# Seven-product pairs: two weight sums on GpSimd and two on VectorE, two buffers of product sums, root applied behind down

## The diff under test

GpSimd makes two of the four weight sums of a pair (s1 and s4), VectorE the other two (s2 and s3). The weights of a pair are split in five parts instead of four, the parts of the sums s3 and s4 by themselves. The product sums `ev` have two buffers, one for even and one for odd pairs; the order of the seven products is p1, p2, p6, p5, p7, p3, p4 (in the first pair of a layer p1, p5, p2, p6, p7, p3, p4) where it was p1, p5, p2, p6, p4, p3, p7. The step `corner`, the low row and the low parts of the hidden tile of a pair stand in the steps of the next pair. GpSimd no longer multiplies the gate by `rstd` a second time; instead VectorE multiplies the result of each down tile by it and then adds to x. The first two down tiles of a block are interleaved.

```diff
-PRODUCTS = ("p1", "p5", "p2", "p6", "p4", "p3", "p7")
-P_PART = {"p1": 0, "p2": 0, "p5": 1, "p6": 1, "p7": 2, "p3": 2, "p4": 3}
+P_PART = {"p1": 0, "p2": 0, "p5": 1, "p6": 1, "p7": 2, "p3": 3, "p4": 4}
+def product_slot(q, p):
+    if P_PART[p] == 1:
+        return 2 + ((p == "p5") == bool(q % 2))
+    return {"p1": 0, "p2": 1, "p7": 4, "p3": 5, "p4": 6}[p]
...
-                steps.extend([("prod", (q, 0)), ("part", (q, 2))])
-                if m == ms[0] and kind == "gate":
-                    steps.append(("part", (q, 3)))
-                steps.extend([("prod", (q, 1)), ("prod", (q, 2))])
-                if head:
-                    steps.extend([("norm_sum", 2), ("norm", 2)])
-                steps.extend([] if end else [("part", (q + 1, 0))])
-                steps.extend([("prod", (q, 3)), ("post", (q, 0)), ("first", q) if end else ("part", (q + 1, 1)), ("prod", (q, 4))])
-                steps.extend([] if end else [("part", (q + 1, 3))])
-                if kind == "up":
-                    steps.append(("gated", q - 1))
-                if not end:
-                    steps.append(("sum", (q + 1, 1)))
-                if not end and (m != ms[-1]):
-                    steps.append(("sum", (q + 2, 0)))
-                steps.extend([("prod", (q, 5)), ("prod", (q, 6)), ("post", (q, 1))])
+            rows = [("corner", q - 1), ("low_row", q - 1)] if q > first else []
+            behind = [("hid_lo", q - 1)] if q > first else []
+            if q == start:
+                steps.extend([("prod", (q, "p1")), ("prod", (q, "p5")), ("part", (q, 2)), ("prod", (q, "p2")), ("prod", (q, "p6")),
+                              ("norm_sum", 2), ("norm", 2), ("add_first", q)])
+            else:
+                ahead_1 = [("part", (q, 1))] if q > first else []
+                steps.extend([("prod", (q, "p1")), *rows, *ahead_1, ("part", (q, 2)), ("prod", (q, "p2")), ("prod", (q, "p6")), *behind,
+                              ("add_first", q), ("prod", (q, "p5"))])
+            steps.extend([("part", (q, 3)), *([("part", (n, 0))] if q < last else [("hi", d0), ("lo", d0)]), ("part", (q, 4)),
+                          ("prod", (q, "p7")), ("add_second", q), *([("sum", n)] if q < last else [("hi", d1), ("lo", d1)]),
+                          ("prod", (q, "p3")), ("high_row", q), ("prod", (q, "p4"))])
+        steps.extend([("corner", last), ("low_row", last), ("hid_lo", last), ("unit", (d0, 0, nk - 2)), ("unit", (d1, 0, nk - 2)),
+                      ("unit", (d0, nk - 2, nk)), ("unit", (d1, nk - 2, nk))])
...
+                    def copy_out(q):
+                        product_full(act, q, "p1")
+                        if q >= 2:
+                            act.wait_ge(high_in, q - 1)
+                        af(ev[:, q % 2, 1, :], psum[:, P_BANK["p1"], 0:HALF], ACT.Copy).then_inc(copied, 1)
+                    def finish_row(q, low):
+                        _, name, m, _ = pairs[q]
+                        k = (m + low) % HID
+                        if name == "gate":
+                            act.wait_ge(S.g_in, m + 1 + low)
+                            af(gated[:, low, :], gated[:, low, :], ACT.Silu).then_inc(S.g_act_s, 1)
+                        else:
+                            act.wait_ge(S.hid_in, m + 1 + low)
+                            af(halves(hid_hi[:, k, :]), row_of(low), ACT.Copy).then_inc(S.hid_hi_s, 1)
...
+                        elif kind == "prod" and j[1] == "p1":
+                            copy_out(j[0])
+                        elif kind in ("low_row", "high_row"):
+                            finish_row(j, int(kind == "low_row"))
...
+                    def add_up(q):
...
+                        v.tensor_tensor(sums[:, 1], a11, sums[:, s1_at(q)], ALU.subtract).then_inc(summed, 1)
+                        v.tensor_tensor(s3[:], a11, a21, ALU.subtract).then_inc(summed, 1)
...
+                        elif kind in DOWN:
...
+                            for h, (a, b) in enumerate(HALVES):
+                                last = v.tensor_tensor(ev[:, 0, 4 + h, :], proj[s][h][:, 0:HALF], rstd[:, a:b], ALU.mult)
+                                last.then_inc(slot_free[s], 1)
+                            tile_read(dve, l, kind, j)
+                            v.tensor_tensor(halves(xT[:, j, :]), halves(xT[:, j, :]), ev[:, 0, 4:6, :], ALU.add).then_inc(S.x_added, 1)
...
-                        elif kind == "gated":
-                            m = pairs[j][2]
-                            for i in range(2):
-                                pool.wait_ge(S.g_act_s, m + i + 1)
-                                nc.gpsimd.tensor_tensor(gated[:, i, :], gated[:, i, :], rstd[:], ALU.mult).then_inc(S.gated_s, 1)
+                                nc.gpsimd.tensor_tensor(sums[:, 1], sums[:, 1], a12, ALU.add).then_inc(s4_in, 1)
...
+                                nc.gpsimd.tensor_tensor(sums[:, s1_at(q)], a2[:, 0:KH, :], a2[:, KH:KT, :], ALU.add).then_inc(s1_in[q % 2], 1)
```

More of the change, by code:

```diff
@@ L235, in build_layer, with residual @@
                   ("stat", ("out", 0))])
-    def residual(kind, m0=0, before_pair=False):
+    def residual(kind, m0=0, pair_next=None):
         for m in range(m0, KT):
[L239 to L243, removed]
+            t = tile(kind, m)
+            more = {5: [("sum", pair_next)], 6: [("part", (pair_next, 0))], 7: [("part", (pair_next, 1))]}.get(m, [])
+            if pair_next is None:
+                more = []
+            if kind == "co":
+                steps.extend([t[0], ("stat", (kind, m - 1)), *more, *t[1:]])
+            else:
+                steps.extend(more + t)
+                if m and kind not in DOWN[:-1]:
+                    steps.append(("stat", (kind, m - 1)))
         if kind not in DOWN[:-1]:
@@ L275, in build_layer @@
     start = len(pairs)
-    steps.extend([("sum", (start, 0)), ("sum", (start, 1)), ("sum", (start + 1, 0))])
-    residual("co", 2, True)
+    residual("co", 2, start)
     for f in range(N_FF):
         ms = range(f * HID, min(FT, (f + 1) * HID), 2)
[L280 to L284, removed]
-                steps.extend([("prod", (q, 0)), ("part", (q, 2))])
-                if m == ms[0] and kind == "gate":
-                    steps.append(("part", (q, 3)))
-                steps.extend([("prod", (q, 1)), ("prod", (q, 2))])
-                if head:
-                    steps.extend([("norm_sum", 2), ("norm", 2)])
-                steps.extend([] if end else [("part", (q + 1, 0))])
-                steps.extend([("prod", (q, 3)), ("post", (q, 0)), ("first", q) if end else ("part", (q + 1, 1)), ("prod", (q, 4))])
-                steps.extend([] if end else [("part", (q + 1, 3))])
-                if kind == "up":
-                    steps.append(("gated", q - 1))
-                if not end:
-                    steps.append(("sum", (q + 1, 1)))
-                if not end and (m != ms[-1]):
-                    steps.append(("sum", (q + 2, 0)))
-                steps.extend([("prod", (q, 5)), ("prod", (q, 6)), ("post", (q, 1))])
-        if f < N_FF - 1:
-            steps.extend([("sum", (len(pairs), 0)), ("sum", (len(pairs), 1)), ("sum", (len(pairs) + 1, 0))])
-        residual(DOWN[f], 0, f < N_FF - 1)
@@ new lines, in build_layer @@
+        qs = [pair(kind, m) for m in ms for kind in ("gate", "up")]
+        first, last = qs[0], qs[-1]
+        nk = min(HID, FT - f * HID)
+        down = [tile(DOWN[f], m) for m in range(2)]
+        d0, d1 = (t[0][1][0] for t in down)
+        early.add(d0)
+        for q in qs:
+            n = q + 1
+            rows = [("corner", q - 1), ("low_row", q - 1)] if q > first else []
[10 more added lines that the diff above has]
+                          ("prod", (q, "p3")), ("high_row", q), ("prod", (q, "p4"))])
@@ L304, in build_layer @@
+        steps.extend([("corner", last), ("low_row", last), ("hid_lo", last), ("unit", (d0, 0, nk - 2)), ("unit", (d1, 0, nk - 2)),
+                      ("unit", (d0, nk - 2, nk)), ("unit", (d1, nk - 2, nk))])
+        if f == N_FF - 1:
+            steps.append(("stat", (DOWN[f], 0)))
+        residual(DOWN[f], 2, len(pairs) if f < N_FF - 1 else None)
     if l == DEPTH - 1:
@@ L361, in __init__ @@
                 elif kind == "prod":
-                    self.done["prod", (j[0], PRODUCTS[j[1]])] = len(self.done)
+                    self.done["prod", j] = len(self.done)
         self.layer_done = [self.done["unit", n - 1] + 1 for n in self.layer_units]
[L364 to L370, removed]
+        runs = [[]]
+        for n, u in enumerate(units):
+            if u["pair"] is None:
+                runs[-1].append(n)
+            elif runs[-1]:
+                runs.append([])
+        for n_run, run in enumerate(runs):
+            shift = (RING - 1 - (len(run) - 1)) % RING if run[-1] + 1 < len(units) else 0
+            for i, n in enumerate(run):
+                self.ring[n] = (i + (shift if n_run == 0 else min(shift, max(0, i - 2)))) % RING
         holder = {}
```

(134 more changed lines are left out.)

122 lines of the change are left out of this document (44 added, 78 removed).

## What the kernel has to compute

```python
xn = rmsnorm(x, g_ffn)
x = x + (jax.nn.silu(xn @ w_gate) * (xn @ w_up)) @ w_down
...
def rmsnorm(x, g):
    xf = x.astype(jnp.float32)
    y = xf * lax.rsqrt(jnp.mean(xf * xf, axis=-1, keepdims=True) + EPS)
    return (y * g.astype(jnp.float32)).astype(x.dtype)
```

## Baseline

| what | value |
|---|---|
| time, median of 3 runs | 1827.73 us (1827.64 to 1830.87) |
| the profiled execution's own time | 1830.89 us |
| its span | 1829.1 us |
| TensorE matmul busy | 1733.0 us, 95% |
| VectorE busy | 1188.5 us, 65% |
| ScalarE busy | 690.5 us, 38% |
| GpSimd busy | 390.9 us, 21% |
| mean granted TensorE clock | 0.99 |

### Its profile

How to read it: one execution, slowest core, us unless ns; L and a number is a source line. 1 busy time by engine, 2 the same in 40 slices (tenths; PEclk the granted TensorE clock), 3 DMA queues, 4 the chain that set the end, 5 groups by cost and what they waited for, 6 DMA issues and landing times.

```text
span 1829.1 us, 33788 instructions
## 1 busy us (share of the span) xinstructions
PE 1733.0 (95%) x13832; PEld 1643.5 (90%) x13832; DVE 1188.5 (65%) x2252; ACT 690.5 (38%) x1206; POOL 390.9 (21%) x242
## 2 busy tenths in 40 slices
PE   7999999999988999999999999999999899989996
PEld 7899889988888998998999988899878889989986
DVE  5675775544588658648666566745448784794774
ACT  4312454434463324333432133533345442332332
POOL 0100000000147156246010000000002561661540
PEclk9999999999999999999999999999999999999998
DMA  5322234224122232232332122342322222323231
GB/s 207 98 59 74 77 95 138 82 86 129 47 81 90 84 86 89 93 92 93 104 121 69 60 74 83 106 131 76 96 93 70 81 93 93 93 72 102 82 98 68
DMA packets 52497, 167.35 MB, mean 91 GB/s; under 512 B 6904, under 2 KB 9976, under 8 KB 51960
## 3 DMA queue, kind: packets, MB, share of 16 engines
q1 hardware_dynamic: 52344, 165.18, 28.9%
HBM read 153.97 MB, written 11.15 MB: 90 GB/s over the span
## 4 chain that ended last, share of the span: by engine, by line
PE 68%; DVE 17%; issue 8%; ACT 6%; DMA 0%; SPq 0%; ACTq 0%; DVEq 0%
PE psum L964 14%; PE psum L966 14%; PE psum L967 14%; PE psum L1004 4%; DVE w_lo L1510 4%; PE psum L1006 4%; PE psum L1005 4%; DVE a_lo L1510 3%; ACT w_hi L1271 3%; PE psum L1198 2%; PE psum L1214 2%; PE psum L1185 1%; DVE w_lo L1504 1%; DVE ev L1524 1%; PE psum L954 1%
## 5 line engine op out<-in xcount | busy, mean ns | idle before, releaser
L966 PE MATMUL psum<-xn_lo,w_hi 128*128 128x272 f32 x1376 | 372.1, 289 | 0.0
L967 PE MATMUL psum<-xn_hi,w_hi 128*128 128x272 f32 x1376 | 371.4, 289 | 0.0
L964 PE MATMUL psum<-xn_hi,w_lo 128*128 128x272 f32 x1376 | 295.4, 296 | 17.1 <-DVE w_lo L1478 10.6
L1969 POOL TENSOR_TENSOR sums<-raw 128x512 f32<-128x512 f32 x44 | 71.0, 1613 | 1057.5 <-DMA raw<-in_weights 980.6
L966 PEld LDWEIGHTS psum<-xn_lo,w_hi 128*128 128x128 f32 x1376 | 260.6, 189 | 0.0
L967 PEld LDWEIGHTS psum<-xn_hi,w_hi 128*128 128x128 f32 x1376 | 260.0, 189 | 0.0
L1004 PE MATMUL psum<-b_hi,w_lo 128*128 128x272 f32 x704 | 210.1, 298 | 44.0 <-DVE a_lo L1510 29.4
L1504 DVE TENSOR_TENSOR w_lo<-raw,w_hi 128x1024 fp32r<-128x1024 f32 (+1 forms) x181 | 219.5, 1214 | 37.9 <-ACT w_hi L1260 36.8
L964 PEld LDWEIGHTS psum<-xn_hi,w_lo 128*128 128x128 f32 x1376 | 215.9, 190 | 23.8 <-DVE w_lo L1478 10.6
L1260 ACT ACTIVATE w_hi<-raw 128x1024 fp32r<-128x1024 f32 (+1 forms) x181 | 185.3, 1032 | 128.0 <-PE psum L967 124.5
L1006 PE MATMUL psum<-b_hi,w_hi 128*128 128x272 f32 x704 | 204.8, 291 | 0.0
(11 more groups left out here) (334 smaller groups left out, 3830.5 us busy)
## 6 DMA issues: line engine op xcount, KB each, us to landing
raw<-in_weights SPq DMA_DIRECT2D x270, 512.0 KB, 3.7
out_k_fm<-kh SPq DMA_DIRECT2D x8, 272.0 KB, 2.5
out_y_fm<-y SPq DMA_DIRECT2D x8, 272.0 KB, 2.3
bias<-in_bias SPq DMA_DIRECT2D x2, 1024.0 KB, 5.7
out_p_att_v<-vtok_a SPq DMA_DIRECT2D x8, 256.0 KB, 2.0
out_mk_fm<-mkT SPq DMA_DIRECT2D x8, 256.0 KB, 4.2
xkT<-in_mem_kT SPq DMA_DIRECT2D x8, 256.0 KB, 3.3
xv<-in_mem_v SPq DMA_DIRECT2D x8, 256.0 KB, 4.1
```

Source lines behind the costliest of these rows:

```text
L964: mm(pb[h][:, 0:HALF], wl, xh[:, a:b], start=first, stop=False)
L966: mm(pb[h][:, 0:HALF], wh, xl[:, a:b], start=False, stop=False)
L967: last = mm(pb[h][:, 0:HALF], wh, xh[:, a:b], start=False, stop=final)
L1969: nc.gpsimd.tensor_tensor(sums[:, 0], a2[:, 0:KH, :], a2[:, KH:KT, :], ALU.add).then_inc(summed, 1)
```

## On the chip

The edit cost 3.2% of the run time.

| | before | after |
|---|---|---|
| time, median of 4 runs | 1829.3 us | 1888.42 us (1885.11 to 1891.89) |
| ratio to before | 1 | 1.032, 95% interval 1.0292 to 1.0348 |
| span of the profiled execution | 1829.1 us | 1888.5 us |
| TensorE busy | 1733.0 us | 1746.8 us |
| VectorE busy | 1188.5 us | 1230.2 us |

A forecast was written before the change was run, and what follows sets the result against it. TensorE was taken to bound the stretch of pairs, at 10.5 us a pair plus waits. The terms -36 - 2 + 74 + 12 gave +48 us, rounded up to 1878 us, between 1848 and 1908; slower 0.88.

The forecast's parts named there:

- The chain at p6: Before p6: TensorE waits 1.95 us in 38 of 44 pairs for part 1, split behind p1; +74 us.
- The waits of before would go, -36 us: In the 44 pairs: TensorE's 36.2 us of waits for low parts of weights should vanish; at best -36 us.
- VectorE would not be faster either, +12 us: In each pair: VectorE's work and idle time make a loop of 12 to 13 us; perhaps another 12 us.
- Down tiles, -2 us: Where the down tiles begin: waits should go as well, perhaps 2 us less.
- the sum rounded up for their longer evacuation: At the down tiles: longer evacuations, for which the sum of +48 us was rounded up to 1878 us.

## Review

### Why the prediction was right

The prediction was 1878 us, between 1848 and 1908, slower; measured were 1888.4 us. The main cause of the 59 us is the order on ScalarE: in 38 of the 44 pairs it waits for the end of the first product, p1, copies it, finishes the low row of the pair before, and only then makes the high parts that the third product, p6, needs, while VectorE and TensorE wait. With ScalarE alone making those high parts before it waits for p1, all other engines as changed, the kernel took 1839.55 us, 48.9 us less. The chain at p6 was right, its end to one per cent; that the sum came within 10 us is in part luck, for other terms missed by 10 to 20 us, in both directions.

**The waits of before would go, -36 us: they went, but what they waited for was read wrongly, and others came.** The prediction had 29.4 us of them as waits for the quarter block that feeds the fifth product. They were p5's, the second product, which waited until VectorE had read the last pair's p5 and p7 out of the same PSUM bank; VectorE did so right behind the quarter block, and p5 started 0.1 us after the end of that sum in all 32 cases. They are gone, with p5 now in fourth place and the product sums in two buffers; which of the two did it was not run by itself. But 19.8 us of others appeared, so only about 16 us were saved: 10.2 us in two waits of some 5 us, at p3 in the first pair of each layer, where VectorE makes the low parts only behind the norm's root; 3.3 us at p5 in the same two pairs; and 6.3 us in twelve waits of 0.52 us at p3 elsewhere. Before the last kind stand the low parts of the hidden tile, which VectorE now makes in 1516 ns each on the mean (722 ns before), beside GpSimd's sums. VectorE's group of them in the kernel after (busy us, mean ns | idle before):

```profile
L1634 DVE TENSOR_TENSOR hid_lo<-ev,hid_hi 128x544 fp32r<-128x544 f32 x44 | 65.5, 1516 | 0.5
```

**A new chain would end at p6, +74 us: right.** The prediction summed the end of p1, the copy, the low row, the high and the low parts to 4.97 us behind the start of p1, and a wait of 1.95 us in 38 of the 44 pairs. Measured were 4.92 us, in 22 of the 38 pairs by just this route; the profile shows a wait of 1.73 us there, for it counts from the end of the last matmul's row, which is longer than the step to the next. 38 such waits are 65.7 us. With the low row finished behind the high parts on ScalarE, which takes 0.56 us out of the chain, TensorE waited 20.7 us less, close to 38 times 0.56. The whole kernel gained 34 us by it, the rest being clock.

**VectorE would not be faster either, +12 us: right, a little too much.** In the other 16 pairs VectorE's rows come too late: in 12 of them ScalarE reaches its copy 0.45 us later than in the 22 and then waits 0.17 us for VectorE's low row, and p6 starts 5.62 to 5.63 us behind the start of p1; in four ScalarE reaches the low row 0.15 us late, and p6 starts at 5.07 to 5.09 us. That adds 9.2 us to the 65.7, 74.9 us at p6 in all. The round trip and not VectorE's load is what costs the most, as three runs show. With the two new sums left out of VectorE the wait was 1.73 us in all 38 pairs, 12.5 us less of waits for low parts, and the kernel took 1889.62 us all the same, as the clock took it back (mean 0.973 against 0.980). With part 1 moved ahead of p1 on both engines it took 1882.63 us, since the low parts then waited behind another row, and VectorE's idle time for high parts rose from 71.4 to 114.6 us. With ScalarE alone making the high parts ahead of its wait for p1 it took 1839.55 us, and there the sums have a price of 27 us. The prediction had the chain; what it doesn't say is that another place for the part, if all engines move it, gains only 6 us.

**Down tiles, -2 us, and the sum rounded up for their longer evacuation: better than that.** The wait of the first down tile for the hidden tile (2.0 us before) is gone, and TensorE's idle time before the down tiles' matmuls is 0.0. Besides, the first pairs of the layers wait less for their operands: 3.5 us instead of 7.7 for b_lo, and 2.8 us for a norm's row are gone. Together with smaller ones TensorE's idle time outside the low parts fell by some 13 us: its whole idle time, span less busy, rose by 45.6 us (141.7 against 96.1), while the waits put down to low parts rose by 58.5.

**What the sum left out: the clock.** TensorE's busy time rose by 13.8 us (1746.8 against 1733.0) with the same 13,832 matmuls. Most of that is the granted clock, 0.980 on the mean against 0.990: behind a wait of 1.73 us at p6 it was 0.50 for some 3 us, and so behind 11 of the 38. An estimate of what is not clock: each wait lengthens the busy time by 0.16 us, the last matmul's row of 0.29 us less the step of 0.1255, and there are 12 more waits for low parts than before (54 against 42), 2 us. 45.6 and 13.8 make the 59.4 us by which the span grew. The prediction summed to 48 us. It lacked 20 us of the waits that came in place of the old ones and the 14 us of busy time; it had 11 us too many at p6, and missed 11 us that the other waits lost. Together that leaves it some 11 us low.

### What to carry to other kernels

When a change moves work into the steps of the next tile, follow the order of every engine that takes part, the little busy ones too: one in-order engine that waits for a product and finishes an old row before it starts what the next product needs puts its whole round trip on the path, though it is busy 37% of the time. A stage that two engines pass to and fro is a loop; to shorten it, take out the round trip (let the helper work ahead), because moving the part to another place of the same order on all engines only moved the wait here. And price an added operation only after that: leaving out the same two sums gained nothing while another wait and the clock stood behind them, and 27 us when the wait was shortened. Last, before a wait is put down to the instruction that the view names, look whether that instruction had long ended: here 29.4 us were put down to a block of weights that ended over 0.7 us before the waiting product started.

### What the runs showed of the hardware that was not expected

- In two of the kernels waits of 1.73 us and more that come back in every pair went with a lower clock. For the same matmuls TensorE was busy 1758.2 us (mean clock 0.973) with the sums left out, 1746.8 us (0.980) in the changed kernel, against 1730.5 us (0.991) with the low row finished later. With part 1 early on both engines, where the waits are nearly as long in total (90.7 us) but in more and shorter pieces (93 against 54; 43.2 us in 36 waits at p6, 22.2 us in 37 at p7), the mean clock stayed at 0.990. TensorE was busy 1743.3 us there, so not all of the busy time is clock. Leaving work out made nothing faster once: 12.5 us of waits gone, 11.4 us more of busy TensorE.
- A VectorE operation with both inputs in SBUF took far longer beside one of GpSimd: the low parts of the half-size part 2 took 686 ns on the mean in the changed kernel and 1634 ns where ScalarE's part 1 was early, since GpSimd's sum then fell on them (1.80 us from 594.73 in one pair, GpSimd's sum from 594.68). The Trainium skill, SBUF — State Buffer, section Who interferes with whom, says that such a VectorE instruction contends with a GpSimd instruction that reads SBUF; the trace agrees. With GpSimd's busy time down from 390.9 to 155.7 us this did not go, it moved to whatever VectorE does right behind part 1 or 2: the low parts of the hidden tile take 1516 ns on the mean in the changed kernel, 722 before.
